# Token sums of squares in four 32-column strips of TensorE, their reciprocal roots spread again by row-strip products

## The chip, the cores and the metric

The kernel runs on the eight cores of one Trainium2 chip, one program with different inputs on each, with no exchange between cores. The metric is the device time in microseconds (us) of the slowest core.

## The reference, cut to what matters

One layer of a hybrid decoder for 1024 prompt tokens and 8 sequences of 8 new tokens (width 1024). Only the first normalisation and its users matter here:

```python
def rmsnorm(x, w):
    xf = x.astype(jnp.float32)
    y = xf * lax.rsqrt(jnp.mean(xf * xf, axis=-1, keepdims=True) + RMS_EPS)
    return (y * w.astype(jnp.float32)).astype(x.dtype)

h = rmsnorm(x, norm1_w)
proj = h @ w_in          # [B gate | C gate | conv input | q | k | v | gates]
```

After it come a short gated convolution, a stick-breaking attention of 8 heads over the prompt or over a paged cache, a merge, an output projection, and an MLP with a second normalisation; then a final one.

## The kernel before, in words

Each core owns one block of 128 prompt tokens and 8 new tokens, but computes keys and values for all the prompt tokens that it sees. Activations lie transposed: the 128 partitions hold features, the columns hold tokens (`ALL` = 1032 = 8 blocks of 128 and the 8 new ones). There is no tile framework: every engine has its own queue, an order written out by hand, and named semaphores.

In order of time on TensorE (PE):

1. `v_step` (L558, products at L560): values of all tokens from the unnormalised x, in three products each (high and low parts of x and of the weight), over eight feature tiles k, into all eight banks of PSUM. Meanwhile ScalarE (ACT) makes the high parts `xh` and squares x, VectorE (DVE) makes the low parts, and GpSimd (POOL) adds the squares of the eight feature tiles into `sqsum` (L479). So `sqsum[p, t]` still has to be summed over the partitions p.
2. When the values end, ACT empties the even banks (L859, `v_act`) and DVE the odd ones (L1044, `v_dve`), the last of them bank 7.
3. Sums of squares (L611): three products of an all-ones 128x128 matrix with 344 columns of `sqsum` each, into banks 0 to 2. All 128 partitions get the same sum. ACT takes the root (L863) and DVE the reciprocal (L1049) on all 1032 columns of 128 partitions; this is `rbc`.
4. Values of the new tokens (L620), 16 products into bank 7. PE waits ahead of them for `v_dve` at `NB // 2` = 4, all four of DVE's copies.
5. Keys (L647): 12 pieces j of 24 products, 344 columns each. DVE multiplies each by `rbc` (L1119, `k_out`) as it leaves PSUM. Pieces 0 to 4 take banks 3 to 7, pieces from 5 on wait for `k_out` at j - 4, the last three take banks 0 to 2.
6. After piece 2, eight 128x128 transposes of `rbc` and a small one (L655, L656) put the token on the partition. DVE picks a column from each, `rcol` and `rcol_n` (L1061, L1063), for the values, which have tokens on partitions. DVE's order is: reciprocals, the eight tiles of `hm` (L1055, the core's own normalised tokens), first three key pieces, then `rcol` and the new values (`new_values`, L1058), then the low parts of the keys.
7. Query, gate and convolution products of `hm` (L553), woven with the attention of the heads, which are also what fills PE there; projections, MLP (L553), final norm.

A product of 4-byte floats stands as two MATMUL instructions in the trace; the `F32R` ones (values and keys) as one.

Of the kernel before, what the change touches and what calls it, by code (L numbers as in the profile page):

```python
# [23 lines left out]
ALU = mybir.AluOpType  # L24
# [5 lines left out]
P = 128  # L30
D = 1024
KT = D // P
# [76 lines left out]

Z_BANK, TURN_BANK, O_BANK, MAIN_BANK, N_MAIN = 0, 2, 4, 5, 3  # L110
SUM2_BANK, SUMF_BANK = 4, 3
R_BANK, NEW_BANK = 0, 7
KEY_BANK, N_KEY = 3, 5

LAST_KEYS = (NPAIR - 1) * N_CHUNK
# [50 lines left out]
def build_program(n_rows):  # L166
# [21 lines left out]
    with ctx:  # L188
# [3 lines left out]
        def place(name, shape, dt=F32):  # L192
            off, size = cursor[0], 4 * shape[1]
            cursor[0] += (size + 31) // 32 * 32
            assert cursor[0] <= nc.sbuf_usable_end, (name, cursor[0])
            return nc.alloc_sbuf_tensor_at(name, shape, dt, offset=off)

        cols = place("cols_t", [P, N_COLS])
        ident, ones = place("ident", [P, P]), place("ones", [P, P])
        cap = place("cap_t", [P, SEQ])  # L200
        pages, page_row, rows = (place(n, [P, N_PAGES], I32) for n in ("pages_t", "page_row", "rows"))
        xm, hm = place("xm_t", [P, KT * COLS]), place("hm", [P, KT * COLS])
# [14 lines left out]
        wvh, wvl = place("wvh", [P, KT * DA], F32R), place("wvl", [P, KT * DA], F32R)  # L217

        cursor[0] = at_keys
        m, x1, x1w, sq = (place(n, [P, KT * OWN]) for n in ("m", "x1", "x1w", "sq"))  # L220
        f = place("f", [P, NF * OWN])
        x2, x2w = place("x2", [P, KT * OWN]), place("x2w", [P, KT * OWN])
        assert cursor[0] <= after_values
# [18 lines left out]
        after_sum = cursor[0]  # L242
        cursor[0] = at_sum
        qf = place("qf", [P, NPAIR * OWN])
        cursor[0] = after_sum


# [50 lines left out]
        cursor[0] = after_ring  # L298
        rt = [place(f"rt{s}", [P, OWN]) for s in range(2)]
        rf, rootf = place("rf", [P, OWN]), place("rootf", [P, OWN])  # L300
        sqf = place("sqf", [P, KT * OWN])
        y = place("y_t", [P, KT * OWN])

        ps = ctx.enter_context(nc.psum_tensor("ps", [P, 8 * 512], F32))
# [1 line left out]
        def bank(b, a=0, e=512):  # L306
            return ps[:, b * 512 + a:b * 512 + e]
# [15 lines left out]
        def f32(t):  # L323
            return t.bitcast(F32)
# [9 lines left out]
        def new_tokens(t, x):  # L334

            return t[half(x)[0], :].rearrange("p (d n) -> p d n", n=QUAD)[:, :, x * NEW:(x + 1) * NEW]

        def half(h):

            a, b = slice(0, HD), slice(HD, P)  # L340
            return (b, a) if h % 2 else (a, b)


        def sem(name):
            return ctx.enter_context(nc.semaphore(name))
# [10 lines left out]
        x_squared, sum_made, xh_first = sem("x_squared"), sem("sum_made"), sem("xh_first")  # L356
        v_done, v_act, v_dve, v_scaled = (sem(n) for n in ("v_done", "v_act", "v_dve", "v_scaled"))
        sums_done, root_made, rbc_made, hm_made = (sem(n) for n in ("sums_done", "root_made", "rbc_made", "hm_made"))
        r_turned, rcol_made = sem("r_turned"), sem("rcol_made")
# [41 lines left out]
        with nc.Block() as block:  # L401
# [62 lines left out]
            def _(pool):  # L464
# [6 lines left out]
                                pattern=[[-1, P]], channel_multiplier=1)  # L471
                g.iota(page_row[:, :], [[0, N_PAGES]], base=0, channel_multiplier=1).then_inc(consts_made, 1)
                g.memset(f32(xn[:, :]), 0.0).then_inc(xn_zero, 1)

                for k in range(1, KT):
                    pool.wait_ge(x_squared, k + 1)
# [59 lines left out]
            def _(pe):  # L536
# [68 lines left out]

                pe.wait_ge(sum_made, KT - 1)
                pe.wait_ge(consts_made, 1)
                pe.wait_ge(v_act, 2)
                pe.wait_ge(v_dve, 1)
                for c in range(N_CHUNK):  # L610
                    pe.matmul(bank(R_BANK + c, 0, CHUNK), ones[:, :], sqsum[:, c * CHUNK:(c + 1) * CHUNK],  # L611
                              start=True, stop=True).then_inc(sums_done, 1)

                pe.wait_ge(v_dve, NB // 2)
                pe.wait_ge(xn_made, 2)
# [15 lines left out]
                for j in range(NPAIR * N_CHUNK):  # L631
                    d, c = divmod(j, N_CHUNK)
                    b = key_bank(j)
                    if j >= LAST_KEYS:

                        pe.wait_ge(rcol_made, 1)
                    elif b == NEW_BANK and j < N_KEY:
                        pe.wait_ge(vnew_step, 1)
                    elif j >= N_KEY:
                        pe.wait_ge(k_out, j - N_KEY + 1)  # L640
                    elif b % 2:
                        pe.wait_ge(v_dve, b // 2 + 1)
                    else:
                        pe.wait_ge(v_act, b // 2 + 1)
                    for k in range(KT):
                        for part, (w_, x_) in enumerate(((wkh, xh), (wkl, xh), (wkh, xl))):
                            ins = pe.matmul(bank(b, 0, CHUNK), tile(w_, k, DA, d * P, (d + 1) * P),  # L647
                                            tile(x_, k, ALL, c * CHUNK, (c + 1) * CHUNK),
                                            start=k == 0 and part == 0, stop=k == KT - 1 and part == 2)
                    ins.then_inc(k_done, 1)  # L650
                    if j == N_CHUNK - 1:

                        pe.wait_ge(rbc_made, N_CHUNK)
                        for b in range(NB):
                            pe.transpose(bank(R_BANK + b // 4, b % 4 * P, (b % 4 + 1) * P), rbc[:, b * P:(b + 1) * P], ident[:, :])  # L655
                        pe.transpose(ps[0:NEW, (R_BANK + 2) * 512:(R_BANK + 2) * 512 + P], rbc[:, SEQ:ALL], ident[:, :]).then_inc(r_turned, 1)  # L656
                    if 0 <= j - LAST_KEYS < N_FIRST:

                        pe.wait_ge(hm_made, KT)
                        pe.wait_ge(k_out, LAST_KEYS)  # L660
                        in_chunk(CHUNKS[j - LAST_KEYS])
# [168 lines left out]
            def _(act):  # L830
# [27 lines left out]
                    act.wait_ge(v_done, b + 1)  # L858
                    A(tile(vals, b, DA), bank(b), ACT.Copy).then_inc(v_act, 1)  # L859

                for c in range(N_CHUNK):
                    act.wait_ge(sums_done, c + 1)
                    A(rbc[:, c * CHUNK:(c + 1) * CHUNK], bank(R_BANK + c, 0, CHUNK), ACT.Sqrt, scale=1.0 / D,  # L863
                      bias=col(AT_EPS)).then_inc(root_made, 1)
                act.wait_ge(vnew_done, 1)
                A(new_part, new_sums(1), ACT.Copy).then_inc(vnew_copied, 1)

                def keys_high(h):

# [41 lines left out]
                def fill_out(e):  # L911
                    if e[0] == "q":

                        wait_acc(e)
                        d = e[1]
                        A(tile(qf, d, OWN), acc(e, 0, OWN), ACT.Copy, scale=HD ** -0.5).then_inc(qf_made, 1)
# [90 lines left out]
            def _(v):  # L1007
# [35 lines left out]
                    v.wait_ge(v_done, b + 1)  # L1043
                    V.tensor_copy(tile(vals, b, DA), bank(b)).then_inc(v_dve, 1)  # L1044

                for c in range(N_CHUNK):
                    v.wait_ge(root_made, c + 1)
                    r = rbc[:, c * CHUNK:(c + 1) * CHUNK]
                    V.reciprocal(r, r).then_inc(rbc_made, 1)  # L1049

                v.wait_ge(rbc_made, N_CHUNK)
                v.wait_ge(cols_in, 16)
                v.wait_ge(xm_in, 16)
                for k in range(KT):
# [3 lines left out]
                def new_values():  # L1058

                    v.wait_ge(r_turned, 1)  # L1060
                    V.tensor_copy(rcol_n[:, :], ps[0:NEW, (R_BANK + 2) * 512:(R_BANK + 2) * 512 + 1])  # L1061
                    for a in range(2):
                        ins = V.tensor_copy(rcol[:, 4 * a:4 * a + 4], bank(R_BANK + a).rearrange("p (b n) -> p b n", n=P)[:, :, 0])  # L1063
                    ins.then_inc(rcol_made, 1)
                    v.wait_ge(vnew_copied, 1)
                    V.tensor_tensor(new_part, new_sums(0), new_part, ALU.add).then_inc(vnew_step, 1)
                    v.wait_ge(vnew_step, 1)
                    v.wait_ge(rcol_made, 1)
                    V.tensor_scalar(vnew[:, :], new_part, rcol_n[:, 0:1], None, ALU.mult).then_inc(vnew_made, 1)

                def scale_values(b):
                    if b % 2 == 0:
# [36 lines left out]
                for d in range(NPAIR):  # L1109
                    for c in range(N_CHUNK):  # L1110
# [12 lines left out]
                    if d == 0:  # L1123
                        new_values()
                    if d < NPAIR - 1:
                        keys_low(d)

# [250 lines left out]
```

## Time and profile before

| | |
|---|---|
| time, three runs | 354.78, 355.26 and 361.5 us; median 355.26 |
| the profiled execution's own time | 355.26 us |
| its span on the slowest core (7) | 353.7 us |
| spans of the eight cores | 352.2 to 353.7 us |
| PE busy | 343.0 us, 97% |
| DVE, ACT, POOL busy | 162.7, 110.0, 51.4 us |

The span runs from the first to the last instruction of a core; the profiled execution's time has 1.56 us more around it. "Idle before" in the rows below is the time that an engine sat still ahead of an instruction, with what released it.

### The profile page before, as it was taken

How to read it: one execution, taken by the hardware profiler on the slowest of the kernel's cores; microseconds unless marked ns; L12 is line 12 of the kernel's file. 1: busy time of each engine (PE TensorE's matmuls, PEld its weight loads, DVE VectorE, ACT ScalarE, POOL GpSimd, SP SyncE). 2: the span in 40 equal slices, each digit the busy share in tenths (PEclk: the TensorE clock that was granted, in tenths of full speed). 3: DMA queues.
4: the chain of work that ended last, by engine and by line, in shares of the span. 5: the costliest groups of instructions: out<-in, count | busy, mean ns of one | idle time of the engine just before them, and what ended most of it. 6: DMA issues, size and time to landing. Idle time of an engine off the chain costs nothing.

```text
span 353.7 us, 7124 instructions; the slowest of 8 cores (352.2 to 353.7 us)
## 1 busy us (share of the span) xinstructions
PE 343.0 (97%) x2697; PEld 325.3 (92%) x2697; DVE 162.7 (46%) x274; ACT 110.0 (31%) x204; POOL 51.4 (15%) x58
## 2 busy tenths in 40 slices
PE   7999999999999999999999999999999999999992
PEld 6888877999999999899899999999999999999991
DVE  1899999354434938777671142133333320000003
ACT  3744132112424876366554502311111100010001
POOL 2266617000001525001000001200000000010000
PEclk9999999999999999999999999999999999999997
DMA  7964338600008899999799999999999888600001
GB/s 175 306 218 149 121 119 266 211 0 2 0 0 270 226 273 282 331 301 242 61 337 335 339 330 343 336 336 338 331 332 334 277 296 252 241 2 0 2 0 63
DMA packets 12432, 74.07 MB, mean 209 GB/s; under 512 B 1768, under 2 KB 2152, under 8 KB 5232
## 3 DMA queue, kind: packets, MB, share of 16 engines
q1 hardware_dynamic: 10656, 68.71, 62.6%
q0 software_dynamic: 1600, 4.77, 4.4%
q8 instruction: 22, 0.36, 0.6%
q10 hardware_dynamic: 144, 0.14, 0.1%
q14 instruction: 10, 0.08, 0.1%
HBM read 72.49 MB, written 1.12 MB: 208 GB/s over the span
## 4 chain that ended last, share of the span: by engine, by line
PE 95%; DMA 2%; DVE 1%; issue 1%; ACT 1%; DVEq 0%; SPq 0%; ACTq 0%
PE ps L553 55%; PE ps L647 13%; PE ps L560 12%; PE ps L795 4%; PE ps L711 2%; PE ps L677 2%; PE ps L749 2%; DMA stage<-xw 2%; PE ps L620 1%; PE ps L731 1%; PE ps L611 1%; PE ps L760 1%; PE ps L689 1%; DVE y_t L1271 0%; DVE rf L1267 0%
## 5 line engine op out<-in xcount | busy, mean ns | idle before, releaser
L553 PE MATMUL ps<-hm,ring 128*128 128x136 f32 (+1 forms) x512 | 64.2, 280 | 0.0
L553 PEld LDWEIGHTS ps<-hm,ring 128*128 128x128 f32 x512 | 62.0, 189 | 1.4 <-issue 0.7
L553 PE MATMUL ps<-x1w,ring 128*128 128x136 f32 x512 | 59.6, 279 | 0.0
L553 PE MATMUL ps<-f,ring 128*128 128x136 f32 x512 | 59.6, 279 | 0.0
L553 PEld LDWEIGHTS ps<-x1w,ring 128*128 128x128 f32 x512 | 59.5, 190 | 0.0
L553 PEld LDWEIGHTS ps<-f,ring 128*128 128x128 f32 x512 | 59.5, 190 | 0.0
L647 PE MATMUL ps<-xh,wkh 128*128 128x344 f32 x96 | 30.9, 322 | 0.0
L647 PE MATMUL ps<-xh,wkl 128*128 128x344 f32 x96 | 30.7, 319 | 0.0
L647 PE MATMUL ps<-xl,wkh 128*128 128x344 f32 x96 | 30.7, 319 | 0.0
L1265 DVE TENSOR_TENSOR x<-ps,x 128x136 f32<-128x136 f32 x8 | 2.4, 300 | 56.2 <-PE ps L553 56.2
L995 ACT ACTIVATE rt<-ps 128x136 f32<-128x136 f32 x32 | 9.1, 283 | 49.8 <-PE ps L553 49.8
L1174 DVE TENSOR_TENSOR_SCAN sp<-sp 128x1024 f32<-128x1024 f32 (+1 forms) x9 | 20.6, 2289 | 6.6 <-ACT sp L966 6.6
L1244 DVE TENSOR_TENSOR t<-rt,rr 128x136 f32<-128x136 f32 x28 | 8.4, 300 | 30.9 <-ACT rt L995 30.9
L479 POOL TENSOR_TENSOR sqsum<-sqsum,stage 128x1032 f32<-128x1032 f32 x7 | 18.8, 2682 | 22.0 <-ACT stage L837 21.6
L999 ACT ACTIVATE sqf<-x 128x136 f32<-128x136 f32 x8 | 2.5, 316 | 55.3 <-DVE x L1265 55.3
L560 PE MATMUL ps<-wvh,xh 128*128 128x512 f32 x64 | 17.8, 397 | 0.9 <-ACT xh L850 0.9
L528 POOL TENSOR_TENSOR sqf<-sqf 128x136 f32<-128x136 f32 x6 | 2.8, 472 | 108.3 <-ACT sqf L999 108.3
L647 PEld LDWEIGHTS ps<-xh,wkh 128*128 128x128 f32 x96 | 18.0, 188 | 0.1
L647 PEld LDWEIGHTS ps<-xh,wkl 128*128 128x128 f32 x96 | 18.0, 188 | 0.0
L874 ACT ACTIVATE kx<-kst 64x1024 fp32r<-64x1024 f32 x8 | 8.5, 1058 | 30.8 <-DVE kst L1119 30.7
L647 PEld LDWEIGHTS ps<-xl,wkh 128*128 128x128 f32 x96 | 18.0, 188 | 0.0
L560 PE MATMUL ps<-wvl,xh 128*128 128x512 f32 x64 | 17.6, 394 | 0.0
(149 smaller groups left out, 470.4 us busy)
## 6 DMA issues: line engine op xcount, KB each, us to landing
ring<-w SPq DMA_DIRECT2D x56, 1024.0 KB, 12.5
stage<-xw SPq DMA_DIRECT2D x7, 776.0 KB, 7.0
stage<-wk SPq DMA_DIRECT2D x4, 512.0 KB, 4.2
stage<-xw SPq DMA_DIRECT2D x2, 388.0 KB, 4.6
xm_t<-xm SPq DMA_DIRECT2D x1, 552.0 KB, 14.1
cap_t<-cap SPq DMA_DIRECT2D x1, 512.0 KB, 5.7
y<-y_t SPq DMA_DIRECT2D x2, 204.0 KB, 2.0
k<-kown POOLq DMA_DIRECT2D x1, 272.0 KB, 10.8
```

The source lines that it names most:

```text
L479: g.tensor_tensor(sqsum[:, :], sqsum[:, :], raw(k), ALU.add).then_inc(sum_made, 1)
L553: ins = pe.matmul(acc(e, 0, width), ring[s][:, c * D + k * P:c * D + (k + 1) * P], xs(k), start=first and k == 0, stop=last and k == KT - 1)
L560: return pe.matmul(bank(b), tile(x_, k, ALL, b * P, (b + 1) * P), tile(w_, k, DA), start=start, stop=stop)
L647: ins = pe.matmul(bank(b, 0, CHUNK), tile(w_, k, DA, d * P, (d + 1) * P), tile(x_, k, ALL, c * CHUNK, (c + 1) * CHUNK), start=k == 0 and p ...
L677: ins = pe.matmul(bank(Z_BANK + c), tile(q_, h, P), tile(kx, h, SEQ, c * 512, (c + 1) * 512), start=part == 0, stop=part == 1)
L711: ins = pe.transpose(bank(b, t * P, (t + 1) * P), w[:, (4 * a + t) * P:(4 * a + t + 1) * P], ident[:, :])
L749: ins = pe.matmul(ps[x * HD:(x + 1) * HD, O_BANK * 512:O_BANK * 512 + P], vals[:, at:at + HD], wt[x][:, b * P:(b + 1) * P], start=b == 0, ...
L795: ins = pe.matmul(acc(e, x * OWN, OWN), ring[s][:, at:at + P], tile(src, k, OWN), start=k == 0, stop=k == NCT - 1)
L874: A(kx[r, h * SEQ:(h + 1) * SEQ], kst[h // 2 % 2][r, 0:SEQ], ACT.Copy).then_inc(k_hi, 1)
L995: A(rt[n % 2][:, :], acc(e, 0, OWN), ACT.Relu).then_inc(free(e), 1)
L1174: V.tensor_tensor_scan(rev, rev, rev, 0.0, ALU.add, ALU.bypass).then_inc(suffix_made, 1)
L1244: V.tensor_tensor(t1[:, :], r, rr2[:, :], ALU.mult).then_inc(f_step, 1)
```

## The change

The sums are made so that each of four strips of 32 partitions holds other tokens, instead of the same sums on all 128:

- Strip q of PSUM's partitions gets tokens 32q to 32q+31 of each of the eight blocks: four products of `ones[:, 0:32]` with 256 columns of `sqsum`, all in bank 0. A fifth, of 8 columns, does the new tokens in strip 0. They no longer wait for DVE's first copy.
- ACT takes the root on 256 columns of all partitions and on 8 columns of 32 partitions, into `rq`; DVE the reciprocal of both.
- DVE turns `rq` in 32x32 blocks (`V.transpose`, 288 columns) and picks `rcol` and `rcol_n` from it. PE's nine transposes are gone. The new values follow here, ahead of `hm`.
- After key piece 0, PE spreads `rq` again over all 128 partitions: for each strip one product with a stationary of 32 rows by 128 columns (`pick`: a row of ones and 31 of zeros) on that strip's 32 rows, into banks 6, 0, 1 and 2. ACT copies them into `rbc` (five copies, written with gaps: 32 columns of each block).
- Key piece 3, whose bank is 6, waits for the copy out of that bank; `hm` on DVE waits for all five copies; the last three key pieces wait for them where they waited for `rcol`.
- POOL makes the tail of `rq` and `pick` with six memsets at the start. ACT's query copy waits for `rcol` (it shares memory with the turned `rq`). `sqf` of the final norm moves onto `sq`.

```diff
-                pe.wait_ge(v_act, 2)
-                pe.wait_ge(v_dve, 1)
-                for c in range(N_CHUNK):
-                    pe.matmul(bank(R_BANK + c, 0, CHUNK), ones[:, :], sqsum[:, c * CHUNK:(c + 1) * CHUNK],
-                              start=True, stop=True).then_inc(sums_done, 1)
+                pe.wait_ge(v_act, 1)
+                for q in range(N_STRIP):
+                    pe.matmul(ps[strip(q), SUM_BANK * 512:SUM_BANK * 512 + NB * STRIP], ones[:, 0:STRIP], of_strip(sqsum, q),
+                              start=True, stop=True)
+                pe.matmul(ps[0:STRIP, SUM_BANK * 512 + NB * STRIP:SUM_BANK * 512 + NB * STRIP + NEW], ones[:, 0:STRIP],
+                          sqsum[:, SEQ:ALL], start=True, stop=True).then_inc(sums_done, 1)
...
-                        pe.wait_ge(rcol_made, 1)
+                        pe.wait_ge(rbc_made, N_STRIP + 1)
+                    elif j == KEY_OF_SPREAD:
+
+                        pe.wait_ge(rbc_made, 2)
...
-                    if j == N_CHUNK - 1:
-
-                        pe.wait_ge(rbc_made, N_CHUNK)
-                        for b in range(NB):
-                            pe.transpose(bank(R_BANK + b // 4, b % 4 * P, (b % 4 + 1) * P), rbc[:, b * P:(b + 1) * P], ident[:, :])
-                        pe.transpose(ps[0:NEW, (R_BANK + 2) * 512:(R_BANK + 2) * 512 + P], rbc[:, SEQ:ALL], ident[:, :]).then_inc(r_turned, 1)
+                    if j == 0:
+
+                        pe.wait_ge(rq_zero, 2 + N_STRIP)
+                        pe.wait_ge(rq_made, 2)
+                        pe.wait_ge(v_act, NB // 2)
+                        for q in range(N_STRIP):
+                            n = NB * STRIP + (NEW if q == 0 else 0)
+                            ins = pe.matmul(bank(SPREAD_BANKS[q], 0, n), pick[strip(q), :], rq[strip(q), 0:n], start=True, stop=True)
+                        ins.then_inc(spread_done, 1)
...
-                for c in range(N_CHUNK):
-                    act.wait_ge(sums_done, c + 1)
-                    A(rbc[:, c * CHUNK:(c + 1) * CHUNK], bank(R_BANK + c, 0, CHUNK), ACT.Sqrt, scale=1.0 / D,
-                      bias=col(AT_EPS)).then_inc(root_made, 1)
+                act.wait_ge(sums_done, 1)
+                act.wait_ge(rq_zero, 1)
+                A(rq[:, 0:NB * STRIP], bank(SUM_BANK, 0, NB * STRIP), ACT.Sqrt, scale=1.0 / D, bias=col(AT_EPS)).then_inc(root_made, 1)
+                at_new = slice(NB * STRIP, NB * STRIP + NEW)
+                A(rq[0:STRIP, at_new], bank(SUM_BANK)[0:STRIP, at_new], ACT.Sqrt, scale=1.0 / D,
+                  bias=cols[0:STRIP, AT_EPS:AT_EPS + 1]).then_inc(root_made, 1)
                 act.wait_ge(vnew_done, 1)
                 A(new_part, new_sums(1), ACT.Copy).then_inc(vnew_copied, 1)
+
+                act.wait_ge(spread_done, 1)
+                A(rbc[:, SEQ:ALL], bank(SPREAD_BANKS[0], NB * STRIP, NB * STRIP + NEW), ACT.Copy).then_inc(rbc_made, 1)
+                for q in range(N_STRIP):
+                    A(of_strip(rbc, q), bank(SPREAD_BANKS[q], 0, NB * STRIP).rearrange("p (b i) -> p b i", i=STRIP),
+                      ACT.Copy).then_inc(rbc_made, 1)
...
-                for c in range(N_CHUNK):
-                    v.wait_ge(root_made, c + 1)
-                    r = rbc[:, c * CHUNK:(c + 1) * CHUNK]
-                    V.reciprocal(r, r).then_inc(rbc_made, 1)
-
-                v.wait_ge(rbc_made, N_CHUNK)
+                v.wait_ge(root_made, 2)
+                at_new = slice(NB * STRIP, NB * STRIP + NEW)
+                V.reciprocal(rq[:, 0:NB * STRIP], rq[:, 0:NB * STRIP]).then_inc(rq_made, 1)
+                V.reciprocal(rq[0:STRIP, at_new], rq[0:STRIP, at_new]).then_inc(rq_made, 1)
+
+                v.wait_ge(rq_made, 2)
+                V.transpose(rqt[:, :], rq[:, :]).then_inc(rqt_made, 1)
+                v.wait_ge(rqt_made, 1)
+                V.tensor_copy(rcol_n[:, :], rqt[0:NEW, NB * STRIP:NB * STRIP + 1])
+                V.tensor_copy(rcol[:, :], rqt[:, 0:NB * STRIP].rearrange("p (b n) -> p b n", n=STRIP)[:, :, 0]).then_inc(rcol_made, 1)
...
+                v.wait_ge(rbc_made, N_STRIP + 1)
                 v.wait_ge(cols_in, 16)
```

## Rows read from the trace of the kernel before

**Rows 1.** Spans of the cores: us, mean granted TensorE clock; the slowest.

```profile
core 7: 353.7 us, clock 0.994
```

**Rows 2.** The page: busy us by engine; the chain's shares by engine.

```profile
PE 343.0 (97%) x2697; PEld 325.3 (92%) x2697; DVE 162.7 (46%) x274; ACT 110.0 (31%) x204; POOL 51.4 (15%) x58
...
PE 95%; DMA 2%; DVE 1%; issue 1%; ACT 1%; DVEq 0%; SPq 0%; ACTq 0%
```

**Rows 3.** Waits of PE, whole span: us in total, times, longest.

```profile
PE ps L560 <- ACT xh L850: 0.9, 1, 0.9
PE ps L677 <- issue: 0.9, 1, 0.9
```

**Rows 4.** The chain in order of time, 8 to 70 us: start, us, what.

```profile
7.87 43.85 PE ps L560 x188
51.72 0.12 issue
51.84 1.97 PE ps L611 x6
53.81 3.80 PE ps L620 x16
57.61 11.33 PE ps L647 x72
68.94 0.87 PE ps L655 x8
69.82 0.11 PE ps L656
```

**Rows 5.** Timeline of PE, 51.3 to 53.9 us: start, us, instructions.

```profile
51.33 0.40 PE L560 MATMUL ps<-wvh,xl 128*128 128x512 f32 x1
...
53.74 0.40 PE L620 MATMUL ps<-wvh,xn 128*40 128x512 f32 x1
```

**Rows 6.** Timeline of DVE, 49 to 64.5 us.

```profile
51.01 2.48 DVE L1044 COPY vals<-ps 128x512 f32<-128x512 f32 x4
53.41 6.63 DVE L1049 RECIPROCAL rbc<-rbc 128x344 f32<-128x344 f32 x3
60.28 2.28 DVE L1055 SCALAR_TENSOR_TENSOR hm<-xm_t,cols_t,rbc 128x138 f32<-128x138 f32 x8 [0.25 <-issue]
64.01 0.52 DVE L1119 TENSOR_TENSOR kst<-ps,rbc 128x344 f32<-128x344 f32 x1 [1.45 <-remote]
```

**Rows 7.** L1044 alone: shortest, median, longest ns; first and last start.

```profile
L1044 DVE COPY vals<-ps x4: 681/682/684, 51.0 to 52.8; 128x512 f32<-128x512 f32 x4
```

**Rows 8.** Timeline of ACT, 46 to 71 us.

```profile
52.76 1.12 ACT L863 ACTIVATE rbc<-ps,cols_t 128x344 f32<-128x344 f32 x2 [1.04 <-PE ps L611]
...
57.71 0.59 ACT L866 ACTIVATE kst<-ps 8x512 f32<-8x512 f32 x1 [2.94 <-issue]
```

**Rows 9.** Timeline, 143.9 to 146.8 us: strip products among full ones.

```profile
143.64 0.82 PE L711 MATMUL ps<-ident,zc 128*128 128x128 f32 x6
...
144.39 1.92 PE L689 MATMUL ps<-kct,qblk 128*32 128x512 f32 x16
...
146.13 0.22 PE L694 MATMUL ps<-kown,qblk 128*32 128x8 f32 x8
...
146.29 0.74 PE L553 MATMUL ps<-hm,ring 128*128 128x138 f32 x4
```

**Rows 10.** Timeline of PE, 163.8 to 166.6 us: weighted sums in column strips.

```profile
164.09 1.96 PE L760 MATMUL ps<-vc,wt_s 128*32 128x128 f32 x64
```

**Rows 11.** Windows at the end: busy by engine, granted clock, DMA share.

```profile
346.00:347.90 1.90, 0.92 (x6) 0.55 (x5) 0.30 (x1) 0.61 (x2) 0.00 (x0) 1.00 0.00 0
347.90:349.50 1.60, 0.00 (x0) 0.00 (x0) 1.00 (x1) 0.37 (x1) 0.00 (x0) 0.95 0.00 0
```

**Rows 12.** Timeline of POOL, 0 to 20 us.

```profile
3.08 0.36 POOL L473 MEMSET xn<- 128x320 f32 x1
15.63 5.14 POOL L479 TENSOR_TENSOR sqsum<-sqsum,stage 128x1032 f32<-128x1032 f32 x2 [12.19 <-ACT stage L837]
```

More of the change, by code:

```diff
@@ L111 @@
 SUM2_BANK, SUMF_BANK = 4, 3
-R_BANK, NEW_BANK = 0, 7
+SUM_BANK, NEW_BANK = 0, 7
+STRIP = 32
+N_STRIP = P // STRIP
+SPREAD_BANKS = (6, 0, 1, 2)
+KEY_OF_SPREAD = 3
 KEY_BANK, N_KEY = 3, 5
@@ L199, in build_program @@
         ident, ones = place("ident", [P, P]), place("ones", [P, P])
+        pick, rq = place("pick", [P, P]), place("rq", [P, NB * STRIP + STRIP])
         cap = place("cap_t", [P, SEQ])
@@ L219, in build_program @@
         cursor[0] = at_keys
-        m, x1, x1w, sq = (place(n, [P, KT * OWN]) for n in ("m", "x1", "x1w", "sq"))
+        m, x1, x1w = (place(n, [P, KT * OWN]) for n in ("m", "x1", "x1w"))
+        at_sq = cursor[0]
+        sq = place("sq", [P, KT * OWN])
+        cursor[0] = at_sq
+        sqf = place("sqf", [P, KT * OWN])
         f = place("f", [P, NF * OWN])
@@ L244, in build_program @@
         qf = place("qf", [P, NPAIR * OWN])
+        rqt = place("rqt", [P, NB * STRIP + STRIP])
+        assert cursor[0] <= after_sum
         cursor[0] = after_sum
@@ L300, in build_program @@
         rf, rootf = place("rf", [P, OWN]), place("rootf", [P, OWN])
-        sqf = place("sqf", [P, KT * OWN])
         y = place("y_t", [P, KT * OWN])
@@ L336, in new_tokens, with strip, of_strip @@
             return t[half(x)[0], :].rearrange("p (d n) -> p d n", n=QUAD)[:, :, x * NEW:(x + 1) * NEW]
+        def strip(q):
+            return slice(q * STRIP, (q + 1) * STRIP)
+        def of_strip(t, q):
+            return t[:, 0:SEQ].rearrange("p (b s i) -> p b s i", s=N_STRIP, i=STRIP)[:, :, q, :]
         def half(h):
@@ L358, in build_program @@
         sums_done, root_made, rbc_made, hm_made = (sem(n) for n in ("sums_done", "root_made", "rbc_made", "hm_made"))
-        r_turned, rcol_made = sem("r_turned"), sem("rcol_made")
+        rq_zero, rq_made, spread_done, rqt_made, rcol_made = (
+            sem(n) for n in ("rq_zero", "rq_made", "spread_done", "rqt_made", "rcol_made"))
         vnew_done, vnew_copied, vnew_step, vnew_made = (sem(n) for n in ("vnew_done", "vnew_copied", "vnew_step", "vnew_made"))
@@ L473, in _ @@
                 g.memset(f32(xn[:, :]), 0.0).then_inc(xn_zero, 1)
+                g.memset(rq[:, NB * STRIP:], 0.0).then_inc(rq_zero, 1)
+                g.memset(pick[:, :], 0.0).then_inc(rq_zero, 1)
+                pool.wait_ge(rq_zero, 2)
+                for q in range(N_STRIP):
+                    g.memset(pick[q * STRIP:q * STRIP + 1, :], 1.0).then_inc(rq_zero, 1)
+                pool.wait_ge(rq_zero, 2 + N_STRIP)
                 for k in range(1, KT):
@@ L859, in _ @@
                     A(tile(vals, b, DA), bank(b), ACT.Copy).then_inc(v_act, 1)
-                for c in range(N_CHUNK):
-                    act.wait_ge(sums_done, c + 1)
-                    A(rbc[:, c * CHUNK:(c + 1) * CHUNK], bank(R_BANK + c, 0, CHUNK), ACT.Sqrt, scale=1.0 / D,
-                      bias=col(AT_EPS)).then_inc(root_made, 1)
+                act.wait_ge(sums_done, 1)
[4 more added lines that the diff above has]
+                  bias=cols[0:STRIP, AT_EPS:AT_EPS + 1]).then_inc(root_made, 1)
                 act.wait_ge(vnew_done, 1)
                 A(new_part, new_sums(1), ACT.Copy).then_inc(vnew_copied, 1)
+                act.wait_ge(spread_done, 1)
+                A(rbc[:, SEQ:ALL], bank(SPREAD_BANKS[0], NB * STRIP, NB * STRIP + NEW), ACT.Copy).then_inc(rbc_made, 1)
+                for q in range(N_STRIP):
+                    A(of_strip(rbc, q), bank(SPREAD_BANKS[q], 0, NB * STRIP).rearrange("p (b i) -> p b i", i=STRIP),
+                      ACT.Copy).then_inc(rbc_made, 1)
                 def keys_high(h):
@@ L915, in fill_out @@
                         d = e[1]
+                        act.wait_ge(rcol_made, 1)
                         A(tile(qf, d, OWN), acc(e, 0, OWN), ACT.Copy, scale=HD ** -0.5).then_inc(qf_made, 1)
@@ L1044, in _ @@
                     V.tensor_copy(tile(vals, b, DA), bank(b)).then_inc(v_dve, 1)
-                for c in range(N_CHUNK):
-                    v.wait_ge(root_made, c + 1)
-                    r = rbc[:, c * CHUNK:(c + 1) * CHUNK]
-                    V.reciprocal(r, r).then_inc(rbc_made, 1)
-                v.wait_ge(rbc_made, N_CHUNK)
+                v.wait_ge(root_made, 2)
[7 more added lines that the diff above has]
+                V.tensor_copy(rcol[:, :], rqt[:, 0:NB * STRIP].rearrange("p (b n) -> p b n", n=STRIP)[:, :, 0]).then_inc(rcol_made, 1)
+                v.wait_ge(vnew_copied, 1)
+                V.tensor_tensor(new_part, new_sums(0), new_part, ALU.add).then_inc(vnew_step, 1)
+                v.wait_ge(vnew_step, 1)
+                v.wait_ge(rcol_made, 1)
+                V.tensor_scalar(vnew[:, :], new_part, rcol_n[:, 0:1], None, ALU.mult).then_inc(vnew_made, 1)
+                v.wait_ge(rbc_made, N_STRIP + 1)
                 v.wait_ge(cols_in, 16)
@@ L1056, in _ @@
                                            op0=ALU.mult, op1=ALU.mult).then_inc(hm_made, 1)
[L1058 to L1069, printed above, removed]
                 def scale_values(b):
@@ L1122, in _ @@
                             query_parts(j - LAST_KEYS)
-                    if d == 0:
-                        new_values()
                     if d < NPAIR - 1:
```

## The prediction

> **What bounds the kernel now.** I read the spans and clocks first: the slowest core takes 353.7 us at a clock of 0.994 [rows 1], so nearly everything ran at the higher of the clock's two levels. The busy shares come next: PE 343.0 us, 97%, and 95% of the chain that ended last is PE [rows 2]. Then PE's waits: two of the largest, 0.9 us each, lie at 7 us and in the attention [rows 3]; none lies in the stretch that the change touches. So a microsecond of PE's own work is worth a microsecond, and work of DVE or ACT is worth nothing unless PE waits for it. The chain in order of time shows the stretch itself: values until 51.72, a gap of 0.12, sums of squares 1.97, new tokens' values 3.80, keys from 57.61, and within them nine transposes, 0.87 + 0.11 us [rows 4]. The change cuts 6.63 us of reciprocals on DVE [rows 6], and that is the large number that must not be counted: PE did not wait for them, as it was in the keys from 57.6 on.
>
> **The sums of squares: 1.97 us of PE work becomes about 0.5, and PE gains 0.10.** The three products took from 51.84 [rows 4] to 53.74, where the new tokens' values start [rows 5]: 1.90 us, 0.633 us for each 344 columns. Four strips of 256 columns: their price has two ends. One after another, each costs 0.633 x 256/344 = 0.47, together 1.88. Side by side the trace has them: L689 sends 512 columns through 32-wide strips, 16 instructions (eight products), and the next line, L694, starts 146.13 - 144.39 = 1.74 us later [rows 9]. That is 0.217 for a product of 512 columns, and 0.11 for 256, 0.44 for four. L760 says the same of 128 columns: 64 instructions in 1.96 us [rows 10]. I take 0.44, and 0.05 for the fifth, small one (L694: eight instructions of 8 columns start within 0.16 us, so a pair is 0.04).
>
> What follows is the point of this stretch. The next thing on PE, the new tokens' values, goes to bank 7, and waits for all four of DVE's copies. These start at 51.01 and are busy for 2.48 us, one behind another, so the last ends at 53.49 [rows 6]; its start at 52.8 and 682 ns [rows 7] say the same. Between a copy's end and PE's start lie 0.15 us: the first copy ends at 51.01 + 0.68 = 51.69 [rows 6, 7], and L611, which waited for it, starts at 51.84 [rows 4]. With the change the new values can thus start at 53.49 + 0.15 = 53.64, where they started at 53.74 [rows 5]: 0.10 us gained, and 1.4 us of the work removed turns into a wait for DVE. Before, the products hid this wait. The start of the sums moves up too (no wait for the first copy: the last value product started at 51.33 [rows 5], and one takes 43.85 / 188 = 0.233 [rows 4], so PE is free at about 51.57), but it ends in the same wait. Even if the strips ran one after another, 51.57 + 1.88 + 0.05 = 53.50 is still ahead of 53.64. So this term is 0.10 whichever way the strips go.
>
> **The transposes.** Nine on PE, 0.87 + 0.11 = 0.98 us, all on the chain [rows 4]. They go: 0.98 gained. What replaces them is on DVE: a turn of 288 columns, which no row shows. Between 1 and 6.6 ns a column (hm: 2.28 us for 8 times 138 columns is 2.1; a reciprocal 6.63 us for 1032 columns is 6.4 [rows 6]; nearly any plain operation lies under that) it is 0.3 to 1.9 us. It is hidden, see below.
>
> **The spread after key piece 0: new on PE, 0.7 us.** Four products with 32 rows and 128 stationary columns, 256 columns each (the first 264), as eight instructions. No row shows strips of rows. Ends: one after another 1.88 us as above, side by side as the column strips are 0.44 [rows 9]. Between them lies a case in which the products overlap and the loads do not: a load now has 128 columns, not 32, and the nearest row with such loads and little to move is L655, 0.87 us for eight instructions [rows 4]. I take the middle of 0.44 and 0.87, about 0.7 with a little for the change of shape on both sides. Below 0.44 nothing speaks for it, as the moving columns alone take that.
>
> The Trainium skill has a price for this ("TensorE: Matmul & The Clock Gate", Part 3, Packing small matmuls): four row tiles of 32 rows with 512 columns ran 3.07 times as fast as one after another. By that, as an estimate, the spread would be 1.88 / 3.07 = 0.61 and the sum 354.8. Against the change speaks "TensorEngine Tiling (Array Packing)", Key Properties: another tiling mode makes the engine drain first. In the trace L689's strips start at 144.39, before the modelled end of the full transposes ahead of it (143.64 + 0.82 = 144.46) [rows 9], so a drain doesn't show there beyond the overlap that is always modelled; two changes of mode around the spread would cost tenths at most by it.
>
> **What hides the rest.** DVE: its copies end at 53.5 and the next operation started at 53.41 [rows 6]. The root is ready by then: ACT's first root started 52.76 - 51.84 = 0.92 after the first product, 0.3 after that product's 0.63 [rows 4, 8]; now the five products end near 52.1, and two roots at about 0.5 and 0.2 (1.12 for two of 344 [rows 8]) end near 53.1. Two reciprocals, 2.21 x 256/344 = 1.64 and 0.2: `rq` is ready near 55.3. PE wants it after piece 0: 53.64 + 3.80 for the new values + 24 x 0.157 (11.33 / 72 [rows 4]) = 61.2. Cover: 5.8 us. Turn and picks end at 56 to 57.5. ACT's copy of new sums ends near 58.2 (57.71 + 0.59, less 0.10 [rows 8]), the new values near 59.7. PE's spread ends at 61.8, ACT's five copies of 0.25 and four times 0.4 or so near 63.9, `hm` (2.28 [rows 6]) near 66.2, the first key piece then. It stood at 64.01 before [rows 6]. Who waits: piece 3 for bank 6, at 61.8 + 2 x 3.77 = 69.3 against about 62.7; piece 4 for the new sums at 73.1 against 59.2; piece 5 for the first key piece out of PSUM, at 76.9 against 66.8; pieces 9 on for all five copies. The smallest cover is 5.8 us. If it were gone each microsecond would show in full. POOL's six memsets come after 3.44 us (0.36 for 320 columns) and it isn't wanted until 15.6 [rows 12]; if they hold up DVE's first cast a little, PE's 0.9 us of waiting at 7 us [rows 3] takes it, as what it waits for there is a transfer and ACT.
>
> **The sum.** 355.26 (the profiled execution, span 353.7 and 1.56 around it, which is also the median of the runs) - 0.10 - 0.98 + 0.70 = 354.9 us.
>
> **Rivals.**
> (a) *Row strips run one after another.* For it: no row shows otherwise, and 4-byte weights of 128 columns are unlike the column strips. Against it: column strips do overlap fully. The spread is then 1.88 and the sum 355.26 - 1.08 + 1.88 = 356.1: slower than before. The change decides against itself from a spread above 1.08 us on.
> (b) *PE is not held by the copies.* If the new values could start right behind the sums, at 51.57 + 0.49 = 52.1, 1.6 us more would be won: 353.3. For it is only that a wait ends where the profile's last copy does, and that DVE might finish earlier; its copies run back to back behind its last split, so little speaks for it.
> (c) *The clock.* PE now stands still from about 52.1 to 53.6 in the middle of dense work. At the end of the span the granted clock is still 1.00 up to 347.9, where the last product stops, and averages 0.95 in the next 1.6 us [rows 11], so it left the higher level (2.4 GHz) for the lower (1.2 GHz) some 1.4 us after the last product. That is as long as the new wait. Against it: at the end PE had also been idle for most of the 1.9 us before (0.92 busy [rows 11]), while here 44 us of full work lie ahead [rows 4], and the waits of 0.9 us [rows 3] left the clock at 0.994. If it fell for the length of the new values, their 3.8 us would double: 354.9 + 3.8 = 358.7.
> (d) *A hidden chain shows.* Turn, spread, copies or `hm` are late somewhere, by a stall like the 1.45 us ahead of the first key piece [rows 6]. It must first eat 5.8 us. Say 1 us then: 356.
>
> **How the numbers follow.** Forecast 0.74, (a) 0.14, (b) 0.04, (c) 0.04, (d) 0.04. The forecast's own terms give 354.6 (spread 0.44) to 355.1 (0.87); the two lower runs of the kernel before lie 0.5 us apart, so its own range is 354.2 to 355.6. (a) with the same spread of runs reaches 356.5. Range 353.9 to 356.5, which leaves out (b), (c) and the tails. About 2% is 7.1 us, what a measurement of this kernel can tell from no change: no case reaches it, so faster 0.01, within 0.98, slower 0.01.
>
> **What would show it.** PE's first product of the new values starts at 53.6, with an idle time of 1.3 to 1.5 us ahead of it put down to DVE's copies; the five sum products lie before 52.2. The spread stands behind 24 key products near 61.2, with no idle time ahead, and takes 0.6 to 0.9 us to the next key product. No transposes behind piece 2. DVE's reciprocals take under 2 us; `hm` ends near 66. From piece 5 on PE's timeline is the old one, 0.4 us earlier. Wrong would be: a start of the new values before 53.3; a spread over 1.1 us; a clock under 1 between 53 and 60; a wait ahead of pieces 1, 3, 4 or 5.

## The result, and the profile after

The changed kernel takes 356.07 us (median of 22 runs, beside 355.23 for the kernel before, 22 runs). Their ratio is 1.0036, with a 95% interval of 1.002 to 1.0053: 1.3 us slower, between 0.7 and 1.9. Some executions show a lower granted clock on one die or both and take longer whatever the kernel, so the ratios here and below leave them out, and where a whole group of kernels ran like that (the last five runs below, at granted clocks of 0.95 to 0.97), its times are compared with each other alone.

Forecast were 354.9, 0.4 us faster, with the whole range 353.9 to 356.5. The time fell inside the range, on the wrong side of no change.

First the spans by core, and the page. Core 7 is 2.8 us above the median of its die (0.8 before), and its execution (357.68 us) is one of the longer ones. It is no good witness for a microsecond, so most of what follows is read on core 0 and on the mean of the eight cores' traces.

```profile
core 0: 352.6 us, clock 0.994
...
core 7: 356.1 us, clock 0.996
die 0 (median of its cores): 353.3 us, clock 0.994
die 1 (median of its cores): 353.3 us, clock 0.994
```

The page of core 7 answers to [rows 2]: PE's busy time and its share of the chain fell, the span grew. Queue 14, which carries instructions, moved eleven packets within the span.

```profile
PE 342.2 (96%) x2700; PEld 324.2 (91%) x2700; DVE 158.1 (44%) x273; ACT 110.2 (31%) x208; POOL 53.1 (15%) x64
...
q14 instruction: 11, 0.09, 0.1%
...
PE 93%; DMA 3%; DVE 1%; issue 1%; ACT 1%; SPq 0%; DVEq 0%; ACTq 0%
```

The page of the kernel before has ten on that queue:

```profile
q14 instruction: 10, 0.08, 0.1%
```

The waits of PE on core 7 (total, times, longest) answer to [rows 3]. The first is the wait that was forecast as 1.3 to 1.5 us. The second, 1.3 us, is a stall in the attention that was 0.9 before. The third and fourth are the start of this core (a transfer of x landed late; PE began its long run of value products at 13.5 us, and the last of them is over 1.0 us later than before). With these, PE's last product ends 1.7 us later on this core than before (349.55 and 347.88 us).

```profile
PE ps L647 <- DVE vals L1086: 1.7, 1, 1.7
...
PE ps L710 <- issue: 1.3, 1, 1.3
...
PE ps L586 <- ACT xh L885: 0.8, 1, 0.8
PE ps L586 <- ACT xh L883: 0.5, 1, 0.5
```

The timeline of PE on core 0, 51 to 57 us, answers to [rows 5] (start, us, instructions). The five strip products are over by 52.5, and PE stands still until 53.27: the wait is 0.77 us here.

```profile
51.51 0.40 PE L586 MATMUL ps<-wvh,xl 128*128 128x512 f32 x1
51.84 0.64 PE L636 MATMUL ps<-sqsum,ones 128*32 128x256 f32 x8
52.30 0.20 PE L638 MATMUL ps<-sqsum,ones 128*32 128x8 f32 x2
53.27 0.40 PE L647 MATMUL ps<-wvh,xn 128*40 128x512 f32 x1 [0.77 <-DVE vals L1086]
...
56.98 0.32 PE L677 MATMUL ps<-xh,wkh 128*128 128x344 f32 x1
```

DVE on the same core answers to [rows 6]. Reciprocals are 1.75 and 0.13 us, the turn of 288 columns is 0.48, and `hm` waits for ACT's copies. PE waits for none of it, as forecast.

```profile
50.53 2.48 DVE L1086 COPY vals<-ps 128x512 f32<-128x512 f32 x4
53.39 1.75 DVE L1090 RECIPROCAL rq<-rq 128x256 f32<-128x256 f32 x1 [0.39 <-ACT rq L898]
55.06 0.13 DVE L1091 RECIPROCAL rq<-rq 32x8 f32<-32x8 f32 x1
55.30 0.48 DVE L1094 STREAM_TRANSPOSE rqt<-rq 128x288 f32<-128x288 f32 x1
...
63.24 2.28 DVE L1109 SCALAR_TENSOR_TENSOR hm<-xm_t,cols_t,rbc 128x138 f32<-128x138 f32 x8 [3.68 <-ACT rbc L906]
```

The spread on core 0, timeline 60.2 to 61.9 us:

```profile
60.61 0.31 PE L677 MATMUL ps<-xl,wkh 128*128 128x344 f32 x1
60.85 0.31 PEld L688 LDWEIGHTS ps<-rq,pick 32*128 32x128 f32 x8 [0.21 <-issue]
60.85 0.71 PE L688 MATMUL ps<-rq,pick 32*128 32x264 f32 x8
...
61.50 0.42 PE L677 MATMUL ps<-xh,wkh 128*128 128x344 f32 x1
...
61.76 0.32 PE L677 MATMUL ps<-xh,wkl 128*128 128x344 f32 x1
```

Key products follow each other at 0.157 us. The last ahead of the spread started at 60.61, so the spread could have begun at 60.77; the next key product starts at 61.50, and the one behind it 0.26 later, 0.10 more than usual. Together the spread takes 61.50 - 60.77 + 0.10 = 0.83 us.

Milestones of PE, and the end of the span, as means over the eight cores of each trace (us; "last value" is the start of the last value product plus 0.233):

| | before | changed |
|---|---|---|
| last value product done | 51.72 | 51.82 |
| first key product | 57.33 | 57.48 |
| first `hm` product (behind key piece 9) | 96.09 | 96.15 |
| PE's last product ends | 346.90 | 346.86 |
| span ends | 352.85 | 353.61 |
| behind PE's last product | 5.94 | 6.75 |

So PE as a whole is no later than before, although core 7 alone is 1.7 us later there. **The loss lies behind PE's last product**: 0.81 us in the mean, and seen on every core (5.79 to 6.25 before, 6.59 to 7.22 after). The operations there are the same to a hundredth; the output transfers aren't. This is the landing of the output `y`, core 0, issue to landing (shortest, median, longest of three), of the kernel before and then of the changed one:

```profile
DMA to landing us min/median/max: 1.8/2.1/2.2
```

```profile
DMA to landing us min/median/max: 1.8/2.4/2.9
```

And this is what the queues carried there on core 0 of the changed kernel, 349.7 to 350.8 us (packets, MB, share of 16 engines). The kernel before has only the first two queues behind 344 us.

```profile
q1 hardware_dynamic: 229, 0.35, 86.9%
q10 hardware_dynamic: 40, 0.03, 7.4%
q14 instruction: 1, 0.01, 4.4%
```

One packet of instructions, 8192 bytes, stands among the last output packets and takes 0.78 us. From the trace of the kernel before it is missing: there the last packet on this queue is over by 307 us on every core.

### The profile page after: what moved, and what is told of

It reads as the page before. It is cut to its first block, busy times and chain, and to the rows that moved or that the text cites. A ratio compares the mean times of both kernels' runs of the same rounds, so it can differ in the third digit from the quotient of the medians.

```text
span 356.1 us, 7145 instructions; the slowest of 8 cores (352.6 to 356.1 us)
## 1 busy us (share of the span) xinstructions
PE 342.2 (96%) x2700; PEld 324.2 (91%) x2700; DVE 158.1 (44%) x273; ACT 110.2 (31%) x208; POOL 53.1 (15%) x64
## 4 chain that ended last, share of the span: by engine, by line
PE 93%; DMA 3%; DVE 1%; issue 1%; ACT 1%; SPq 0%; DVEq 0%; ACTq 0%
PE ps L579 54%; PE ps L677 13%; PE ps L586 11%; PE ps L828 4%; DMA stage<-xw 3%; PE ps L744 2%; PE ps L710 2%; PE ps L782 2%; PE ps L647 1%; PE ps L764 1%; DVE vals L1086 1%; PE ps L793 1%; PE ps L722 1%; ACT xh L885 0%; DVE y_t L1310 0%
## 5 line engine op out<-in xcount | busy, mean ns | idle before, releaser
L586 PE MATMUL ps<-wvh,xl 128*128 128x512 f32 x64 | 17.3, 394 | 0.0
```

Of the source, the lines that this page charges most:

```text
L586: return pe.matmul(bank(b), tile(x_, k, ALL, b * P, (b + 1) * P), tile(w_, k, DA), start=start, stop=stop)
```

## The experiments

There are twelve runs. "Tail" is the time from PE's last product to the span's end, in the mean over the eight cores of a trace; "packets" are those of queue 14. ACT's instructions are counted as the trace records them, waits included, without its two drains: 435 in the kernel before, 443 in the changed one.

**Eight more instructions on POOL.**

```diff
+                for x in range(8):
+                    g.memset(pad[:, x:x + 1], 0.0)
```

> The kernel before with eight more one-column memsets on POOL near the start (the change gives POOL eight more instructions too), and nothing else. In the changed kernel PE's last product ends at 346.86 us in the mean of the eight cores, where it ended at 346.90 before, but the span goes on for 6.75 us behind it instead of 5.95, and an eleventh packet of 8 KB on the instruction queue 14 (ten before) stands beside the last output transfer. Theory T1: POOL's instruction stream has crossed the edge of a block, and its fetch delays the output: here the eleventh packet is there, the tail is 6.7 us, and the time is 0.7 to 0.8 us above the kernel before. Theory T2 (the output tile lies at another address, as the tile ahead of it moved, and its transfer is slower for that): tail 5.95, time as before. Theory T3 (the block is ACT's, whose stream grew by eight as well): tail 5.95, ten packets.

Measured: ten packets, tail 6.10. So T1 falls: the block isn't POOL's.

**Eight more instructions on ACT.**

```diff
                 A(spare[:, :], ones[:, 0:1], ACT.Square)
+                for x in range(8):
+                    A(pad[:, x:x + 1], ones[:, 0:1], ACT.Square)
```

> The kernel before with eight more one-column activations on ACT at its start, and nothing else. T1 (the extra block is POOL's): tail 5.95 us, ten packets, time as before within 0.3. T2 (address of the output tile): the same. T3 (the extra block is ACT's): eleven packets, tail 6.7, time 0.7 to 0.8 above the kernel before.

Measured: eleven packets, tail 6.79, and the landing of `y` as in the changed kernel. Nothing else of the change is in this kernel. T3 holds for the trace; T2 falls too, as the eight memsets on POOL moved the tiles by the same amount. The time doesn't show the 0.8 us: the ratio to the kernel before was 0.999, with an interval of 0.9944 to 1.0036 that is too wide for it. The landing of `y` on core 0:

```profile
DMA to landing us min/median/max: 1.8/2.3/2.8
```

**New tokens' values behind key piece 0.**

```diff
-                for k in range(KT):
-                    both = (tile(xn, k, XN), wvh, XN)
...
                     if j == 0:
+                        new_value_products()
```

> The changed kernel with the sixteen products of the new tokens' values moved from ahead of key piece 0 to behind it. Key piece 0 needs bank 3, which is DVE's second copy, not its fourth. Theory that PE's wait for the fourth copy (1.5 to 2.4 us between the last value product and the new values, of which 0.6 is work) is what eats the gain of the strips: it falls to about 0.3, so key and new values together start and end 1.0 to 1.3 us earlier, and the time is 1.0 to 1.3 below the changed kernel. Rival (the wait only moves: the spread now comes as late but the reciprocals or ACT's copy hold it, or key piece 0 waits for the second copy as long): less than 0.4 gained, with idle time ahead of piece 0 or of the spread.

Measured: PE's last product at 345.31 in the mean, 1.55 earlier than in the changed kernel (0.15 of it because the values ended earlier), tail 6.73. The chain on core 0 has no gap left between strips, keys, new values and spread:

```profile
51.87 0.56 PE ps L636 x7
52.43 0.03 PE ps L638
52.46 3.96 PE ps L678 x24
56.43 3.71 PE ps L648 x16
60.14 0.65 PE ps L689 x6
```

The ratio to the kernel before was 0.9998 (0.9969 to 1.0027): no gain over the kernel before that this interval can show, where PE's last product is 1.6 us earlier than there and the tail 0.8 longer.

**No selecting matrix.** All 32 rows of a strip are equal, so the all-ones tile does the spread, with a factor of 1/32 in ACT's copies.

```diff
...
-                            ins = pe.matmul(bank(SPREAD_BANKS[q], 0, n), pick[strip(q), :], rq[strip(q), 0:n], start=True, stop=True)
+                            ins = pe.matmul(bank(SPREAD_BANKS[q], 0, n), ones[strip(q), :], rq[strip(q), 0:n], start=True, stop=True)
...
```

> The changed kernel without the selecting matrix: the spread multiplies by the all-ones tile, which sums the 32 equal rows of a strip, and ACT's five copies scale by 1/32. POOL has one instruction more than before instead of eight; ACT's, DVE's and PE's streams are those of the change, and the output tile lies where the change has it. T1 (POOL's block): ten packets on queue 14, tail 5.95 us, time 0.7 to 0.8 below the changed kernel, so within 0.4 of the kernel before. T2 (address): tail stays 6.7. T3 (ACT's block): eleven packets, tail 6.7. All say: PE's milestones up to its last product as in the changed kernel, spread 0.9 us.

Measured: eleven packets, tail 6.71, the same spread. With the eight idle activations this kernel shares ACT's 443 instructions, while POOL has one more than before. T3 again. Ratio 1.0038 (0.9977 to 1.0099).

**The five copies on DVE.**

```diff
-                    A(of_strip(rbc, q), bank(SPREAD_BANKS[q], 0, NB * STRIP).rearrange("p (b i) -> p b i", i=STRIP),
-                      ACT.Copy).then_inc(rbc_made, 1)
...
+                    V.tensor_copy(of_strip(rbc, q), bank(SPREAD_BANKS[q], 0, NB * STRIP).rearrange("p (b i) -> p b i", i=STRIP)).then_inc(rbc_made, 1)
```

> The changed kernel with the five copies of the spread roots moved from ACT to DVE, which stands idle there: ACT has 437 instructions, as against 435 before, 443 in the changed kernel and 443 in the kernel with eight idle activations; the last two showed the eleventh packet and a tail of 6.8 us behind PE's last product, in the mean of eight cores. Theory T3 (ACT's stream crossed the edge of a block, fetched beside the last output transfer): ten packets, tail 5.95 to 6.2 us, time 0.6 to 0.8 below the changed kernel (356.0), that is 355.2 to 355.4. Rival (anything that lengthens the program lengthens the tail, or the copies on DVE are late for PE): tail 6.8, or idle time ahead of key piece 3 or 5.

Measured: 354.41 us, ratio to the kernel before 0.9982 (0.995 to 1.0015), tail 6.07. The tiles lie where the changed kernel has them, so T2 falls by this run too. I had expected ten packets. There are eleven on seven of the eight cores, but the eleventh comes at 353.5 to 354.2 us, behind the end of the span, when the outputs have landed; on core 0 nothing but this packet is moved from 352.6 us on:

```profile
DMA packets 1, 0.01 MB, mean 3 GB/s; under 512 B 0, under 2 KB 0, under 8 KB 0
```

So it seems that not the block as such costs but the moment at which it is fetched; the runs with 445 instructions below test that. The time fell further than expected (0.5 us below the kernel before, where 355.2 to 355.4 meant none), within what the interval allows.

**Both: keys first, copies on DVE.**

> The changed kernel with both: new tokens' values behind key piece 0, and the five copies on DVE. If the two effects are separate they add: PE's last product at about 345.3 us as with the keys first, tail 5.95 to 6.2, time 1.7 to 2.2 below the changed kernel and about 1.0 below the kernel before, near 354.0. If the tail only looks shorter because PE ends later, or the other way round, the sum is that of one alone.

Measured: 353.86 us, ratio to the kernel before 0.9961 (0.9933 to 0.9988), 1.4 us faster, between 0.4 and 2.4. PE's last product at 345.24, tail 6.00: the two effects add.

**Bank 7 emptied by ACT, in the changed kernel.**

```diff
+                act.wait_ge(v_done, NB)
+                A(tile(vals, NB - 1, DA), bank(NB - 1), ACT.Copy).then_inc(v_act, 1)
...
-                pe.wait_ge(v_dve, NB // 2)
+                pe.wait_ge(v_act, NB // 2 + 1)
```

> The changed kernel with bank 7 emptied by ACT, behind its four even banks, instead of by DVE as its fourth copy. Theory W (the start of the new values is pinned by DVE's fourth copy, 0.25 us behind its end, in every core): the new values now start some 0.9 to 1.1 us behind the last value product, where it was 1.95 in the mean of eight cores; PE's last product is 0.9 to 1.0 us earlier. Rival (PE stands still for another reason, as the drain behind the strips or the small fifth product): the distance stays above 1.7 us.

Measured: 354.27 us, ratio 0.9971 (0.9933 to 1.0009). From the last value product to the new values it is 1.11 us instead of 1.95, to the first key product 4.82 instead of 5.66, and PE's last product is at 345.47. Theory W holds. PE still stands still for a while, now for ACT's copy. The timeline of PE on core 0:

```profile
51.39 0.64 PE L636 MATMUL ps<-sqsum,ones 128*32 128x256 f32 x8
51.84 0.20 PE L638 MATMUL ps<-sqsum,ones 128*32 128x8 f32 x2
52.41 0.39 PE L647 MATMUL ps<-wvh,xn 128*40 128x512 f32 x1 [0.36 <-ACT vals L894]
```

This kernel has 445 instructions on ACT, two more than the changed one, and its tail is 6.08. The eleventh packet is there, but at 346.2 us, and `y` is issued from 347.6 on (rows of two views of core 0: queues from 346.0 to 346.6, timeline at the end):

```profile
q14 instruction: 1, 0.01, 3.2%
```

```profile
347.63 0.38 ACTq L1048 DMA_DIRECT2D y<-y_t  x1
348.06 0.84 SPq L477 DMA_DIRECT2D y<-y_t  x2
```

**The same in the kernel before.**

> The kernel before with bank 7 emptied by ACT. In its trace the new values started 0.25 us behind the end of DVE's fourth copy on all eight cores, so theory W says that they were already pinned there, and that the three full sum products (1.9 us) would end only a little earlier: the distance from the last value product to the new values was 1.86 in the mean and falls to the products' own time, 1.9 plus any wait ahead of them for DVE's first copy, or 1.6 to 1.9: gain 0 to 0.2 us. Were the rival of before right (strips worth their 1.4 us by themselves), the changed kernel would have shown it. Time within 0.3 of the kernel before.

Measured: 354.56 us, ratio 0.9984 (0.996 to 1.0009). From the last value product to the first key product it is 5.55 us instead of 5.61. The full products fill that time; without the strips the moved copy is worth 0.06 us. Once neither kernel waits for DVE's fourth copy, the strips are worth 5.55 - 4.82 = 0.73 us up to the first key product; the two times, 354.27 and 354.56, can't be told apart.

**The changed kernel again, on the last chip.**

> The changed kernel itself, beside the kernel before and the next three on one chip. ACT has 443 instructions. Both theories: 0.7 to 1.3 us above the kernel before, tail behind PE's last product 6.7 us, the eleventh packet at about 350 us.

Measured: 368.08 us, the kernel before 367.44: 0.64 apart, a little less than expected. Tail 6.75.

**Ten idle activations, and eight again.**

> The kernel before with ten idle activations at ACT's start, where an earlier one had eight: 445 instructions instead of 443 (before: 435). Theory T3': what costs is not the extra block but when it is fetched. Seen so far: 437 instructions, fetched after the end of the work (354 us), tail 6.0 to 6.1; 443, fetched at 350 us beside the last output transfers, tail 6.7 to 6.8; 445 (bank 7 to ACT), fetched at 346 us, before they are issued, tail 6.1. So here, with nothing else changed: fetch at about 346 us, tail 6.0 to 6.2, time as the kernel before within 0.3 us, though there is more code than with eight. Rival (more code costs more): tail 6.7 or more, time 0.8 above the kernel before.

> The kernel before with eight idle activations at ACT's start once more, timed on the same chip as the one with ten. T3': fetch at 350 us, tail 6.8, time 0.6 to 0.9 above the kernel before. Rival (the 0.8 us of tail is seen in the trace alone, and the time doesn't follow it): time as before.

Measured: with ten 367.06 us, with eight 368.09, without any 367.44. Tails 6.05 and 6.73. The kernel with more code is 1.0 us faster. With ten, the block is fetched at 355.0 us on core 0 and `y` issued from 356.45 on (rows of two views, queues from 354.9 to 355.6 and timeline); with eight it is fetched at 357.9, beside `y`.

```profile
q14 instruction: 1, 0.01, 4.9%
```

```profile
356.45 0.37 ACTq L1007 DMA_DIRECT2D y<-y_t  x1
```

The rival falls, and among these kernels the time follows the tail: 0.65 us above the kernel before with eight. With ten it is 0.4 below, a little more than the 0.3 that was allowed for, and why is open. The landing of `y` on core 0, with ten and then with eight:

```profile
DMA to landing us min/median/max: 1.8/2.2/2.4
```

```profile
DMA to landing us min/median/max: 1.8/2.4/2.7
```

**The best version again.**

> The changed kernel with the keys first and the copies on DVE once more, beside the changed kernel and the kernel before on one chip: 1.0 to 1.4 us below the kernel before and 1.7 to 2.4 below the changed kernel, as its PE ends 1.6 us earlier than in the changed kernel and its tail is 0.75 shorter.

Measured: 366.68 us, 0.8 below the kernel before and 1.4 below the changed one, both less than expected. Tail 5.99.

All kernels by ACT's number of instructions:

| ACT instructions | kernels | eleventh packet | tail, us |
|---|---|---|---|
| 435 | before; eight more on POOL | none | 5.94; 6.10 |
| 437 | copies on DVE; both, twice; before with bank 7 on ACT | at the very end, `y` landed; on a few cores none | 6.07; 6.00, 5.99; 6.00 |
| 443 | changed, twice; eight on ACT, twice; keys first; no matrix | beside `y` | 6.75, 6.75; 6.79, 6.73; 6.73; 6.71 |
| 445 | bank 7 on ACT; ten on ACT | before `y` is issued | 6.08; 6.05 |

The six traces with 443 instructions hold 48 cores. On all of them the last block is fetched 0.4 to 1.0 us behind the last issue of `y`, and their tails are 6.47 to 7.53 us; on the 64 cores of the other eight traces they are 5.79 to 6.29. Where the packet took longest, 1.2 to 1.5 us, the tail was longest too, 7.1 to 7.5; but packets of only 0.3 us went with 6.7 to 6.8.

## Why the prediction was wrong

**The step that failed** is "The sum". It has three terms, all from the stretch, and puts the time behind PE's last product at nothing, without a reason; "From piece 5 on PE's timeline is the old one, 0.4 us earlier" stops at PE. Behind it the change costs 0.81 us, by no operation of its own but by the length of ACT's program: 443 instructions, where a block of 8 KB is fetched beside the last output. The same 0.8 us come with eight idle activations and without the change, and go when ACT is two instructions longer or six shorter. The Trainium skill says in "Runtime: NRT & Kernel Launch", Instruction fetch mechanics, that an engine's code comes in blocks through a DMA queue of the sequencer's own, while it executes; the queue is in this trace. It gives 16 KiB a block; the packets on this queue are of 8 KB. It calls the cost mostly hidden. For ACT that fits, as its operations at the end keep their distances to a hundredth of a microsecond; the transfer beside the block is the one that lands later. How the packet holds it up inside the DMA engines, no run shows.

**The start of the new values**: forecast 0.10 us earlier; from the last value product to the first key product it became 5.66 us instead of 5.61, 0.05 later. The mechanism was right: PE stands still for DVE's fourth copy, and the strips' gain goes there. With bank 7 emptied by ACT the same stretch takes 4.82 us, 0.84 less. Rival (b) didn't happen. The term of 0.10 was mis-sized because I took 0.15 us from a copy's end to PE's start, from the first copy and L611. From the fourth copy to the new values it is 0.25 to 0.26 on all eight cores of both traces, so 53.49 + 0.25 is 53.74, the very start of before: the term should have been nothing.

**The strips of columns** ran side by side: 0.46 us to the fifth product (51.84 to 52.30), forecast 0.44.

**The spread**: forecast 0.70, measured 0.83. Its four products do run side by side. But each of the two rounds (a product is two instructions) takes 0.31 to 0.33 us, where a round of 256 columns takes 0.22 in the column strips, and the step into it and out of it costs 0.09 and 0.10. The same price shows at the other changes between full products and strips in these traces, and the trace of before had it already, against what the prediction read from [rows 9]: the column strips at 144 us start 0.20 us behind the last full transpose, where transposes follow each other at 0.11. The modelled ends hid it; the distance between starts shows it. It isn't the wait for a semaphore, as the transposes of before, with a wait ahead, followed the keys at the usual 0.16. The Trainium skill states in "TensorEngine Tiling (Array Packing)", Key Properties, that a change of mode drains the engine; these steps agree with it. In exchange for the transposes (0.98) the spread (0.83) should then gain 0.15 between the first key product and the first `hm` product, and 0.14 was gained on seven cores (38.75 to 38.62), not 0.28; core 7 stood still once more. Rival (a), 1.88 us, didn't happen, nor (c): the clock stayed at 1.00 through the stand-still of core 0 (51.8 to 53.3 us) and through the longer one of core 7 (51.5 to 66.0 us). Nor did rival (d): DVE's and ACT's chain ended early enough, with `hm` at 65.5 on core 0 (66.2 was worked out).

Summed up, PE's part was forecast at -0.38 us. Without core 7 it is -0.26 (294.76 from the last value product to PE's end, 295.02 before), of which the stretch gives 0.12, all by the spread in place of the transposes, and the rest comes later: 0.2 us are gained at 154 us, for a reason that no run shows, and a part of it is lost again. The tail adds 0.81. That makes about +0.6; the measured change is 0.7 to 1.9. What the rest is stays open: from the last value product to PE's end the cores of the changed kernel's one trace take 294.1 to 297.0 us, and the slowest of eight cores is what counts.

How far the 0.8 us of tail stand in the time is shown less firmly than in the traces: apart from the ratio of the changed kernel itself it rests on the last five runs, and the first measurement with eight idle activations, 0.999 (0.9944 to 1.0036), doesn't show it.

## What to carry to other kernels

When work ahead of a wait is cut, find the exact instant that the wait ends, from its own rows in every core's trace, before a gain is booked; then move work that doesn't need the wait in front of it. Here that turned the same change from 1.3 us slower to 1.4 us faster, together with the copies moved to DVE.

When a kernel ends in small output transfers, look at the instruction queue beside them: a few instructions more or fewer on one engine (ACT here; eight more on POOL did nothing) can move a block's fetch onto the output. Two kernels that differ by under a microsecond may differ by that alone.

## What the runs showed of the hardware

- A packet of 8 KB on the queue of instructions takes 0.31 us at the least and 1.5 or less in 99 of 100 cases (the longest of 1212 took 4.2). Where the one of ACT's code meets the last output transfer of 204 KB, this one lands in 2.9 instead of 2.1 us (means of eight cores 2.92 and 2.12).
- Four row strips of 32 rows with 128 stationary columns start 7 ns apart and run side by side, loads too; a round of four with 256 to 264 columns takes 0.31 to 0.33 us.
- Between full products and strips, of rows or of columns, the next start comes 0.09 us later than usual on the way in, and about 0.10 on the way out.
- DVE turns 128x288 elements of four bytes in 32x32 blocks in 0.48 us; nine transposes on PE took 0.98.
